# Streamed columns and PSUM writes of the linear blocks in alternating runs of eight

## The edit

`woven` regards the 256 columns of an operand as two halves of 128 and each half as 16 runs of eight, and takes run 0 of the first half, run 0 of the second, run 1 of the first, and so on. The streamed operand and the PSUM output of a matmul go through the same view, so every column lands where it did before. It is applied to both kinds of linear block and to the second product of the feed-forward block, with runs of eight; the matmuls of the last output block (L959), the attention products and the transposes stay as they are.

```diff
+RUN = 8
...
+            def woven(ap, run):
+
+                if run is None:
+                    return ap
+                return ap.rearrange("p (h k e) -> p k h e", h=2, e=run)
+
-            def linear(key, act, kcs, feature_major, m=P, before=None, bank=None):
+            def linear(key, act, kcs, feature_major, m=P, before=None, bank=None, run=RUN):
...
                             if feature_major:
-                                ins = nc.tensor.matmul(ps[b][0:m, half * T:half * T + T],
-                                                       w[wk][:, half * m:half * m + m], x[xk_], start=first, stop=last,
-                                                       skip_group_check=True)
+                                ins = nc.tensor.matmul(woven(ps[b][0:m, half * T:half * T + T], run),
+                                                       w[wk][:, half * m:half * m + m], woven(x[xk_], run),
+                                                       start=first, stop=last, skip_group_check=True)
                             else:
-                                ins = nc.tensor.matmul(ps[b][:, half * T:half * T + T],
-                                                       x[wk][:, half * P:half * P + P], w[xk_], start=first, stop=last,
-                                                       skip_group_check=True)
+                                ins = nc.tensor.matmul(woven(ps[b][:, half * T:half * T + T], run),
+                                                       x[wk][:, half * P:half * P + P], woven(w[xk_], run),
+                                                       start=first, stop=last, skip_group_check=True)
...
-                            ins = nc.tensor.matmul(down[2 * t + c][:, q * TILE_N:q * TILE_N + TILE_N],
-                                                   act[xk_][:, kc, t * P:t * P + P], w[wk][:, at:at + TILE_N],
+                            ins = nc.tensor.matmul(woven(down[2 * t + c][:, q * TILE_N:q * TILE_N + TILE_N], RUN),
+                                                   act[xk_][:, kc, t * P:t * P + P],
+                                                   woven(w[wk][:, at:at + TILE_N], RUN),
```

## The computation

```python
def hybrid_mixer(x, w_in, ...):
    proj = x @ w_in                                  # 1024 x 7680
    ...
    merged = (g[:, :, 0] * (ya @ w_branch[0]) + g[:, :, 1] * (yb @ w_branch[1])
              + g[:, :, 2] * (yc @ w_branch[2]))
    return merged @ w_mix_out

def memory_cross_attention(x, mem, xa_q, xa_kv, xa_o):
    q = (x @ xa_q) ...
    k, v = jnp.split(mem @ xa_kv, 2, axis=-1)
    ...
    return o @ xa_o

def conv_ffn(x, ffn_w_in, ffn_conv_w, ffn_conv_b, ffn_w_out):
    u, gt = jnp.split(x @ ffn_w_in, 2, axis=-1)      # D_FF = 2816
    a = dwconv(gt, ffn_conv_w) + ffn_conv_b
    return (jax.nn.silu(a) * u) @ ffn_w_out
...
def _layer(x, mem, positions, ...):                  # the third layer
    proj = _rms_norm(x, g_pre_mix) @ w_in
    ...
    x = x + _rms_norm(merged @ w_o, g_post_mix)
    return x + _rms_norm(_conv_ffn(h2, w_ffn_up, conv_w, conv_b, w_ffn_down), g_post_ffn)
```

## The kernel as it stood

| | |
|---|---|
| time, median of 2 runs | 1626.93 us (1625.9 to 1627.97) |
| span of the profiled execution | 1626.6 us |
| mean granted TensorE clock | 0.999 |
| TensorE busy (matmuls) | 1609.4 us, 99% |
| TensorE busy (weight loads) | 1579.7 us, 97% |
| VectorE busy | 1155.2 us, 71% |
| ScalarE busy | 869.1 us, 53% |
| transfers | 308.12 MB, 189 GB/s |

### Profiler output for the unedited kernel

The page is one execution under the profiler, slowest core; times in us unless marked ns, Lnnn a source line. Parts: engine busy times, 40 slices in busy tenths (PEclk is TensorE's granted clock), DMA queues, the critical chain, the costliest instruction groups (busy, mean ns, idle before and its releaser), DMA issues.

```text
span 1626.6 us, 32152 instructions
## 1 busy us (share of the span) xinstructions
PE 1609.4 (99%) x13616; PEld 1579.7 (97%) x13616; DVE 1155.2 (71%) x1730; ACT 869.1 (53%) x1305; POOL 51.4 (3%) x81
## 2 busy tenths in 40 slices
PE   9999999999999999999999999999999999999998
PEld 8999999999999999999999999999999999999998
DVE  7687878658566768967974966668576545886777
ACT  5556544646444455565355554455755555464554
POOL 3130000000000010000000000000000000000000
PEclk9999999999999999999999999999999999999999
DMA  9984557535656475546663565655555454556562
GB/s 320 298 253 144 171 193 245 190 131 189 205 181 206 157 252 195 169 131 207 219 237 129 169 214 178 205 176 181 173 185 169 143 182 142 183 173 203 180 204 97
DMA packets 84031, 308.12 MB, mean 189 GB/s; under 512 B 11056, under 2 KB 11216, under 8 KB 81712
## 3 DMA queue, kind: packets, MB, share of 16 engines
q1 hardware_dynamic: 77280, 279.33, 51.5%
q0 software_dynamic: 6608, 26.74, 5.4%
HBM read 300.41 MB, written 6.29 MB: 189 GB/s over the span
## 4 chain that ended last, share of the span: by engine, by line
PE 89%; DVE 8%; ACT 2%; issue 1%; DMA 0%; SPq 0%; DVEq 0%; ACTq 0%
PE general L625 56%; PE general L629 14%; PE scores L667 5%; PE attention_out L667 3%; PE probs_transposed L667 3%; DVE weights_lo L1615 2%; PE attention_out L819 2%; PE scores L752 1%; PE probs_transposed L771 1%; ACT weights_hi L1159 1%; PE scores L843 1%; DVE x_tok L1689 1%; DVE x_tok L1686 1%; DVE xT_lo_part L1625 1%; PE attention_out L863 1%
## 5 line engine op out<-in xcount | busy, mean ns | idle before, releaser
L1615 DVE TENSOR_TENSOR weights_lo<-raw_weights,weights_hi 128x1024 fp32r<-128x1024 f32 x525 | 633.2, 1222 | 363.3 <-ACT weights_hi L1159 360.6
L1159 ACT ACTIVATE weights_hi<-raw_weights 128x1024 fp32r<-128x1024 f32 x525 | 553.0, 1058 | 378.2 <-PE general L625 209.3
L625 PE MATMUL general<-xT_hi_part,weights_hi 128*128 128x256 f32 x2432 | 682.0, 280 | 3.1 <-DVE weights_lo L1615 3.1
L625 PE MATMUL general<-xT_lo_part,weights_hi 128*128 128x256 f32 x2432 | 675.1, 278 | 0.0
L625 PE MATMUL general<-xT_hi_part,weights_lo 128*128 128x256 f32 x2432 | 675.1, 278 | 0.0
L625 PEld LDWEIGHTS general<-xT_hi_part,weights_hi 128*128 128x128 f32 x2432 | 458.1, 188 | 9.2 <-issue 7.5
L625 PEld LDWEIGHTS general<-xT_lo_part,weights_hi 128*128 128x128 f32 x2432 | 458.1, 188 | 0.4
L625 PEld LDWEIGHTS general<-xT_hi_part,weights_lo 128*128 128x128 f32 x2432 | 458.3, 188 | 0.0
L1955 DVE SCALAR_TENSOR_TENSOR exp_ring<-general,param_cols,exp_ring 128x255 f32<-128x255 f32 (+1 forms) x176 | 76.7, 477 | 46.3 <-ACT exp_ring L1355 44.8
L1355 ACT ACTIVATE exp_ring<-general,param_cols 128x256 f32<-128x256 f32 x88 | 45.0, 561 | 69.7 <-PE general L625 69.7
L629 PE MATMUL general<-weights_hi,xT_hi_part 128*128 128x256 f32 x272 | 76.6, 282 | 0.2 <-DVE xT_lo_part L1647 0.2
(11 more groups left out here) (325 smaller groups left out, 2941.6 us busy)
## 6 DMA issues: line engine op xcount, KB each, us to landing
raw_weights<-in_stream SPq DMA_DIRECT2D x525, 512.0 KB, 4.3
attention_area<-in_ln_rows POOLq DMA_DIRECT2D x9, 1024.0 KB, 5.1
bias_scratch<-in_rpb POOLq DMA_DIRECT2D x32, 96.0 KB, 10.3
attention_area<-bias_scratch POOLq DMA_DIRECT2D x2, 1536.0 KB, 12.3
attn_outputs<-gates POOLq DMA_DIRECT2D x16, 128.0 KB, 7.3
memT_hi<-memT_scratch POOLq DMA_DIRECT2D x2, 1024.0 KB, 5.9
memT_lo<-memT_scratch POOLq DMA_DIRECT2D x2, 1024.0 KB, 9.9
attention_area<-in_mem SPq DMA_DIRECT2D x2, 512.0 KB, 5.6
```

Source lines behind the costliest of these rows:

```text
L625: ins = nc.tensor.matmul(ps[b][0:m, half * T:half * T + T], w[wk][:, half * m:half * m + m], x[xk_], start=first, stop=last, skip_group_ch ...
L1159: nc.scalar.activation(hi_half(h), raw_half(h), ACT.Copy).then_inc(*hi_done.more())
L1615: nc.vector.tensor_tensor(lo_half(h), raw_half(h), hi_half(h).bitcast(F32), ALU.subtract).then_inc(*lo_done.more())
```

## Expected

The prediction took TensorE to bound the kernel, so changes to streamed matmuls reach the end almost whole. About 1 ns won per matmul, or 13 us, gave 1626.9 - 13 = 1614 us, between 1550 and 1690.

## Measured

Run time went up by 5.7%.

The kernel takes 1719.18 us (median of two runs, 1719.07 and 1719.29), against 1626.93 before: a ratio of 1.057, 95% interval 1.054 to 1.060. It is slower by 92 us.

The account below looks back on a forecast made before the run.

Parts of the forecast that it names:

- TensorE bounds the kernel: Whole kernel: TensorE is busy 1609.4 of 1626.6 us at the top clock; VectorE, ScalarE and transfers have slack.
- a change per matmul arrives almost whole at the end: 12,552 changed streamed matmuls: whatever one gains or loses goes to the kernel's end almost whole.
- the 7 to 11 ns: Each streamed matmul: time beyond 106.7 ns for 256 columns at 2.4 GHz, ascribed to memory access, not issue.
- about 1 ns per matmul: Changed matmuls: the small part of the excess expected to be won, 13 us in all; at most 110 us.
- the excess: Changed matmuls: spacing of 115.5 ns over 106.7 ns of columns, at most 110 us to win over 12,552.
- the sign: Changed matmuls: turning between halves was expected to make the kernel faster, by 13 us.
- The other side: Changed matmuls: 32 turns cost 16 more cycles, 6.7 ns each, 84 us, giving 1711 us; slower by over 2%: 0.24.
- Its picture: Changed matmuls: each of 32 turns costs a TensorE cycle; contiguous reading costs about one in sixteen columns.
- a limit by the weight load: Changed matmuls: if the weight load, running for 97% of the span, sets the excess, nothing changes; no separate chance given.

## Afterwards

### Why the prediction was wrong

The prediction was 1614 us, 1550 to 1690, and the time is 1719 us.

Main cause: TensorE reads the streamed operand from SBUF more slowly when the read turns between the two halves of the 256 columns in runs of eight (the weave). Each of 12,552 matmuls starts about 8 ns later after the one before (123.2 ns in place of 115.1), 101 us in all, and TensorE, busy for 99% of the span, hands 92 us of it on to the end; the rest was made up by shorter waits. It is the read alone: with the read woven and the PSUM write plain the kernel took 1719.16 us, with the write woven and the read plain 1626.44 us.

- That TensorE bounds the kernel, and that a change per matmul arrives almost whole at the end, held: the busy time of the three changed lines grew by 97.4 us, the span by 90.7, at the same granted clock and with the same instructions and bytes.
- That the 7 to 11 ns between the spacing and the 106.7 ns of pure columns come from memory access was inferred from two samples, 113 ns where x streams and 118 ns where the weights stream, as if the spacing went with the operand that is read. It doesn't: in the kernel before, blocks of both kinds run at 113.3 and at 117.8 ns, even with the same tiles. What these nanoseconds are stays open.
- The step that failed is the next one: "I expect that only a small part is" won, "about 1 ns per matmul". I took the excess for something that spreading the addresses could only relieve. No row showed a stream of this kind to run faster when it is broken up; the sign had no support. The term measured +8.1 ns by the spacing, where -1 was forecast.
- The other side was named: 6.7 ns per matmul, 84 us, 1711 us. It came within 8 us of the measured time, at a chance of 0.24 and outside the range. The closeness is in part luck: the cost was 8.1 ns per matmul, not 6.7, and the shorter waits took back about half of the difference. Its picture, one cycle for each of the turns beyond what plain reading costs, isn't confirmed. Weaving the halves in runs of 64, 32, 8 and 4 cost 2, 38, 92 and 132 us: 4, 8, 32 and 64 runs, so the cost grows with the number of turns, but in no proportion. And 32 runs of eight in other orders cost 43 us (even, then odd ones), 52 us (descending) and 41 us (eight passes); even and odd runs of four, 64 in all, cost 35 us. The order of the addresses decides too, not the number of breaks alone. Turning between the two halves, 512 bytes apart, was the costliest order tried at runs of eight.
- That a limit by the weight load would leave the time as it was didn't come about. The weight load isn't ruled out as a partner: when the weights stream in eight passes over their columns, the mean spacing is 122.8 to 122.9 ns with `merged`, `xT` or `memT` stationary and 117.2 to 117.9 ns with `ffn_act` or `memory_out`, although the same buffers are streamed. This would fit a collision between the two reads of TensorE, the streamed one and that of the weight load, which depends on where both operands lie. No run moved an operand or took the weight load away, so this is argued, not shown. Nor do the runs show why the cost sets in between runs of 64 and of 32.

The Trainium skill, page "Advanced Engine Details and Errata", section "PSUM Cachelines", says that any non-contiguous pattern slows matmuls significantly. By that rule the write-only kernel should have been slow; it took 1626.44 us against 1629.23 us for the kernel before beside it, so for runs of eight the measurement contradicts it. The same section also asks that every two consecutive elements be contiguous; runs of eight meet that, and the measurement agrees with it. The section "SBUF Cachelines" gives lines of 16 bytes, with full performance while accesses stay in a line. Runs of four float32 fill such a line of 16 bytes, and yet in the weave they cost 132 us, so that rule doesn't price it.

### What to carry to other kernels

Keep the streamed operand of a matmul contiguous when TensorE's stream sets the time: breaking it into runs of 4 to 32 columns cost 2 to 8% here. If columns have to be permuted, do it on the PSUM write, where alternating runs of eight, the one order tried there, cost nothing measurable; in the read keep runs of 64 or more. A spacing with unexplained nanoseconds doesn't say which way a change of access order will go, and two samples don't say what it goes with: compare several blocks with the same operands first. Then halve the change into its read and its write side, which here took two runs to find the whole cost.

### What the runs showed of the hardware

- The plain stream has two spacings, 113.3 and 117.8 ns, each held for most or all of a block. Neither kind of operand fixes which: with `xT` stationary and the weights streamed it was 117.8 ns in one block (57 to 68 us) and 113.3 in another (132 to 143 us). In the kernel before, 60% of the starts came at most 115 ns after the last one; with the woven read none did. Losing the faster spacing alone is worth some 33 us over 12,552 matmuls (117.7 - 115.1 ns), estimated from these means.
- An unchanged block moved as well. The last output block reads and writes in plain order in both kernels. Its first and last starts in the views by source line, before and then after:

```profile
L959 PE MATMUL general<-weights_hi,merged_hi x16: 276/276/276, 1424.6 to 1429.7; 128*128 128x256 f32 x16
```

```profile
L967 PE MATMUL general<-weights_hi,merged_hi x16: 280/280/281, 1502.4 to 1507.7; 128*128 128x256 f32 x16
```

It went from 113.3 to 117.8 ns per matmul, and to the same 117.8 with the read alone woven, but stayed at 113.3 with the write alone woven and with runs of 64. In the six other orders of the read, all of which cost time, it was 117.7 to 117.9. The spacing of a plain stream thus depends on what ran ahead of it too; how that is carried over was not tried.
- In the changed kernel the spacing is 123.3 ns for every pair of operands but the branch products (122.2 to 122.5 ns), while in even-odd order (116.8 to 119.9 ns) and in eight passes (117.1 to 122.9 ns) the means vary with the pair.
